# Dealing out the gate units of a two-branch token mixer anew

### What does this kernel compute?

```python
h = rmsnorm(x, g_mix[l])
proj = h @ w_in[l]
q_sb, k_sb, v_sb, q_dl, k_dl, v_dl, gate_pre = jnp.split(proj, split_points, axis=-1)
gates = jax.nn.sigmoid(gate_pre + b_gate[l])
g_sb, g_dl = gates[..., :D_MODEL], gates[..., D_MODEL:]
y_sb = stick_breaking_attention(split_heads(q_sb, SB_HEADS), split_heads(k_sb, SB_HEADS),
                                split_heads(v_sb, SB_HEADS))          # 8 heads of 64
y_sb = merge_heads(y_sb) @ w_sb_out[l]
y_dl = dilated_window_attention(rope(split_heads(q_dl, DIL_Q_HEADS)), # 12 query heads, 4 key heads
                                rope(split_heads(k_dl, DIL_KV_HEADS)),
                                split_heads(v_dl, DIL_KV_HEADS))
y_dl = merge_heads(y_dl) @ w_dil_out[l]
x = x + (g_sb * y_sb + g_dl * y_dl) @ w_o[l]
```

### What was edited?

The fillers are dealt out in another order: three first-branch gates follow the first 17 projections, the remaining projections come next, then the other five gates with output units of the first attention between them, and at the end of the list four gates of the second branch with the last output units. The end loop, unrolled, holds the other four gates of the second branch and all eight dilated units. One more half unit stands before the first head, two more at the last head, one more in each of the first five dilated blocks. Keys come before queries in the projections. The gates take other places in memory, some in buffers that rope no longer needs, and the tanh of a gate that comes before the last head's suffix product is put off until after it.

```diff
-MIX_ORDER = ([("q", 0, 0), ("k", 0, 0), ("v", 0, 0), ("q", 1, 0), ("k", 1, 0), ("v", 1, 0),
-              ("rk", 0, 0), ("q", 2, 0), ("k", 2, 0), ("v", 2, 0), ("rq", 0, 0), ("rq", 0, 1),
-              ("q", 3, 0), ("k", 3, 0), ("rq", 0, 2), ("v", 3, 0), ("rv", 0, 0)]
-             + [("rk", 1, 0)] + [("rq", 1, g) for g in range(NG)] + [("rv", 1, 0)])
+PROJ = ([("k", 0, 0), ("q", 0, 0), ("v", 0, 0), ("k", 1, 0), ("q", 1, 0), ("v", 1, 0),
+         ("rk", 0, 0), ("k", 2, 0), ("q", 2, 0), ("v", 2, 0), ("rq", 0, 0), ("rq", 0, 1),
+         ("k", 3, 0), ("q", 3, 0), ("v", 3, 0), ("rq", 0, 2), ("rv", 0, 0)]
+        + [("rk", 1, 0)] + [("rq", 1, g) for g in range(NG)] + [("rv", 1, 0)])
+FIRST = 17
+EARLY_GATES = 3
+EARLY_DL = 4
+MIX_ORDER = (PROJ[0:FIRST] + [("gate", m, 0) for m in range(EARLY_GATES)] + PROJ[FIRST:] + [("sb", 0, 0)]
+             + [u for m in range(EARLY_GATES, KD) for u in (("gate", m, 0), ("sb", m - EARLY_GATES + 1, 0))]
+             + [("gdl", 0, 0), ("sb", 6, 0), ("gdl", 1, 0), ("sb", 7, 0), ("gdl", 2, 0), ("gdl", 3, 0)])
+END_ORDER = [("gdl", 4), ("dil", 0), ("dil", 1), ("dil", 2), ("gdl", 5), ("dil", 3), ("dil", 4), ("gdl", 6),
+             ("dil", 5), ("dil", 6), ("gdl", 7), ("dil", 7)]
 FFN_A = 0
 MIX = 2 * NF + len(CHUNKS) * KD
-MIX_UNITS = len(MIX_ORDER)
-GATE = MIX + MIX_UNITS
-END = GATE + 2 * KD
-WO = END + 2 * KD
+END = MIX + len(MIX_ORDER)
+WO = END + len(END_ORDER)
 FFN_B = WO + KD
 UNITS = FFN_B + 2 * NF + len(CHUNKS) * KD
-SB_FILL = ((3, 1), (1, 1), (4, 1), (2, 2), (4, 1), (3, 1), (2, 2), (1, 1))
-DL_FILL = (2,) * 16
+SB_FIRST = 5
+SB_FILL = ((3, 1), (1, 1), (4, 1), (2, 2), (4, 1), (3, 1), (2, 2), (3, 1))
+DL_FILL = (3,) * 5 + (2,) * 11
...
-GATE_COLS = ((0, 1024), (1024, 512))
-END_COLS = ((0, 1024), (1024, 256))
+GATE_COLS = {"gate": slice(0, 1024), "sb": slice(1024, 1536)}
+END_COLS = {"gdl": slice(0, 1024), "dil": slice(1024, 1280)}
...
-              for half in (("Us",) if u >= GATE and (u - GATE) % 2 else ("Ua", "Ub"))]
+              for half in (("Us",) if unit_kind(u)[0] == "sb" else ("Ua", "Ub"))]
+    tanhs = []
+
+    def tanh():
+        while tanhs:
+            s.append(("tanh", tanhs.pop(0)))
 
     def fill(n):
         for _ in range(n):
             half, u = halves.pop(0)
             s.append((half, u))
 
-            if MIX < u <= GATE and half == ("Ub" if MIX_ORDER[u - 1 - MIX][0] in ("rq", "rk") else "Ua"):
+            if is_proj(u - 1) and half in ("Us", "Ub" if unit_kind(u - 1)[0] in ("rq", "rk") else "Ua"):
                 s.append(("fin", u - 1))
-            if half == "Ub" and u >= GATE:
+            if half == "Ub" and unit_kind(u)[0] in ("gate", "gdl"):
                 s.append(("gate", u))
+                tanhs.append(u)
+                if ("suffix", 2 * SB_PAIRS - 1) in s:
+                    tanh()
             if half == "Us":
                 s.append(("merge", u))
 
     fill(2)
     s.append(("norm", 1))
-    fill(4)
+    fill(SB_FIRST)
...
-                unused = sb("unused", [P, 4616], F32, att)
-                gsb_tiles = sb("gsb_tiles", [P, KD, SEQ], F32, att)
+                unused = sb("unused", [P, 1544], F32, att)
+                gd_tiles = sb("gd_tiles", [P, EARLY_DL, SEQ], F32, att)
+                unused2 = sb("unused2", [P, 3584], F32, att)
+                gsb_tiles = sb("gsb_tiles", [P, EARLY_GATES, SEQ], F32, att)
...
-            return gsb_tiles[:, KD - 1 - m, :]
+            if m < EARLY_GATES:
+                return gsb_tiles[:, m, :]
+            return (rope2[:, 0, :], rope2[:, 1, :], roped[:], cos[:], sin[:])[m - EARLY_GATES]
+
+        def gate_at(u):
+
+            what, m = unit_kind(u)[0:2]
+            if what == "gate":
+                return gsb(m)
+            return gd_tiles[:, m, :] if m < EARLY_DL else gdl[:, m % 2, :]
...
-                elif kind == "gate":
-
+                elif kind == "tanh":
+
+                    what, m, _ = unit_kind(w)
                     act.wait_ge(acc_read[w % RING], reads(w, 0) + 1)
                     act.wait_ge(hbias_made, 1)
-                    m = (w - GATE) // 2
-                    act.activation(gsb(m), gsb(m), ACT.Tanh, scale=0.5,
-                                   bias=hbias[:, 0, m:m + 1]).then_inc(gate_done, 1)
+                    act.activation(gate_at(w), gate_at(w), ACT.Tanh, scale=0.5,
+                                   bias=hbias[:, int(what == "gdl"), m:m + 1]).then_inc(gate_done, 1)
...
-            for i in range(KD // 4):
-                for j in range(8):
-                    v = END + 8 * i + j + 2
-                    split_hi(v, 0, unit_width(v))
-                    m = 4 * i + j // 2
-                    if j % 2 == 0:
-                        act.wait_ge(acc_read[(END + j) % RING], reads(END + j, 2 * i) + 1)
-                        act.activation(gdl[:, j // 2 % 2, :], gdl[:, j // 2 % 2, :], ACT.Tanh, scale=0.5,
-                                       bias=hbias[:, 1, m:m + 1]).then_inc(gate_done, 1)
-                    else:
-                        act.wait_ge(merge_step, m + 1)
-                        act.activation(mg_hi[:, m, :], part[:, 0, :], ACT.Copy, scale=0.5).then_inc(mg_hi_done, 1)
+            for u in range(END, WO):
+                what, m = unit_kind(u)
+                split_hi(u + 2, 0, unit_width(u + 2))
+                if what == "gdl":
+                    act.wait_ge(acc_read[u % RING], reads(u, 0) + 1)
+                    act.activation(gate_at(u), gate_at(u), ACT.Tanh, scale=0.5,
+                                   bias=hbias[:, 1, m:m + 1]).then_inc(gate_done, 1)
+                else:
+                    act.wait_ge(merge_step, m + 1)
+                    act.activation(mg_hi[:, m, :], part[:, 0, :], ACT.Copy, scale=0.5).then_inc(mg_hi_done, 1)
...
+            for u in range(END, WO):
+                what, m = unit_kind(u)
+                s = u % RING
+                split_lo(u + 2, 0, unit_width(u + 2))
+                dve.wait_ge(unit_done, u + 1)
+                if what == "gdl":
+                    dve.tensor_tensor(gate_at(u), acc[s][:], rstd[:], ALU.mult).then_inc(acc_read[s], 1)
+                else:
+                    tile = gate_at(END + END_ORDER.index(("gdl", m))) if m >= EARLY_DL else gd_tiles[:, m, :]
+                    dve.wait_ge(gate_done, m + (KD + 1))
+                    dve.scalar_tensor_tensor(part[:, 1, :], tile, 1.0, acc[s][:], ALU.add,
+                                             ALU.mult).then_inc(acc_read[s], 1)
+                    dve.wait_ge(acc_read[s], reads(u, 0) + 1)
+                    if m:
+                        dve.wait_ge(mg_lo_done, m)
+                    dve.tensor_tensor(part[:, 0, :], gsb(m), part[:, 1, :], ALU.add).then_inc(merge_step, 1)
+                    dve.wait_ge(merge_step, m + 1)
+                    dve.wait_ge(mg_hi_done, m + 1)
+                    dve.scalar_tensor_tensor(mg_lo[:, m, :], part[:, 0, :], 0.5, mg_hi[:, m, :].bitcast(F32),
+                                             ALU.mult, ALU.subtract).then_inc(mg_lo_done, 1)
...
-            with pe.Fori(0, KD // 4) as i:
-                for j in range(0, 8, 2):
-                    unit(END + j, 2 * i, xg, K8)
-                    if j == 0:
+            for u in range(END, WO):
+                what, m = unit_kind(u)
+                if what == "gdl":
+                    unit(u, 0, xg, K8)
+                else:
+                    if m == 0:
                         pe.wait_ge(ys_done, 2 * (SB_PAIRS + DL_PAIRS))
-                    unit(END + j + 1, 2 * i, yd, K8[0:DL_PAIRS])
+                    unit(u, 0, yd, K8[0:DL_PAIRS])
```

More of the change, by code:

```diff
@@ L84, in chunk_base, with unit_kind, is_proj @@
     return base + sum(2 * n + KD for _, n in CHUNKS[:c])
+def unit_kind(u):
+    return MIX_ORDER[u - MIX] if u < END else END_ORDER[u - END]
+def is_proj(u):
+    return MIX <= u < END and unit_kind(u) in PROJ
 def unit_width(u):
@@ L93, in unit_width @@
                 return n * P
[L94 to L97, removed]
+    if MIX <= u < WO:
+        return {"sb": SB_PAIRS * P, "dil": DL_PAIRS * P}.get(unit_kind(u)[0], KD * P)
     return KD * P
@@ L174, in mix_kind, with nth @@
     return MIX_ORDER[u - MIX]
+def nth(u):
+    return PROJ.index(mix_kind(u))
 def through(*units):
-    return max(MIX_ORDER.index(u) for u in units) + 1
+    return max(PROJ.index(u) for u in units) + 1
 ROPES = [u for u in FINS if mix_kind(u)[0] in ("rq", "rk")]
@@ L399, in reads @@
         def reads(u0, i):
-            n = len([u for u in range(u0 % RING, u0, RING) if not MIX <= u < GATE])
+            n = len([u for u in range(u0 % RING, u0, RING) if not is_proj(u)])
             return n + i
@@ L457, in _ @@
             ffn(FFN_A, A["w13a"], A["w2a"], True)
[L458 to L462, removed]
+            for u in range(MIX, END):
+                what, m, _ = unit_kind(u)
+                if is_proj(u):
+                    load(u, 0, A["wmix"][nth(u)])
+                elif what == "gdl":
```

(54 more changed lines are left out.)

### What does the profiler show before the change?

How to read it: one execution, slowest core, us unless ns; L and a number is a source line. 1 busy time by engine, 2 the same in 40 slices (tenths; PEclk the granted TensorE clock), 3 DMA queues, 4 the chain that set the end, 5 groups by cost and what they waited for, 6 DMA issues and landing times.

```text
span 1125.3 us, 15594 instructions
## 1 busy us (share of the span) xinstructions
PE 1101.4 (98%) x6033; PEld 943.5 (84%) x6033; DVE 770.2 (68%) x1090; ACT 543.7 (48%) x870; POOL 2.7 (0%) x6
## 2 busy tenths in 40 slices
PE   8999999999999999999999999999999999999996
PEld 6888899988998788877777778788898899889985
DVE  7876378745868778678765556667774578637864
ACT  6554155523644456567755543425552355415642
POOL 0000000000000000000000000000000000000000
PEclk9999999999999999999999999999999999999999
DMA  8323233332324212111112113422233323333222
GB/s 295 96 75 113 75 113 113 113 94 94 93 73 131 79 39 75 56 38 53 51 57 75 52 57 96 142 94 94 90 104 106 95 94 113 94 94 113 82 68 75
DMA packets 34295, 103.18 MB, mean 92 GB/s; under 512 B 4144, under 2 KB 7472, under 8 KB 34224
## 3 DMA queue, kind: packets, MB, share of 16 engines
q1 hardware_dynamic: 34224, 102.21, 28.9%
HBM read 100.10 MB, written 2.10 MB: 91 GB/s over the span
## 4 chain that ended last, share of the span: by engine, by line
PE 85%; DVE 6%; ACT 4%; issue 3%; SPq 1%; DMA 1%; POOL 0%; POOLq 0%; DVEq 0%; ACTq 0%
PE acc_pair L1208 24%; PE acc_pair L1209 24%; PE acc_pair L1210 24%; PE pair_bank L1208 2%; PE pair_bank L1210 2%; PE pair_bank L1209 2%; DVE w_lo L785 1%; PE bank L1208 1%; PE bank L1210 1%; PE bank L1209 1%; ACT rope L646 1%; ACT w_hi L487 1%; DMA w_raw<-in_w13a 1%; PE bank L1216 1%; PE bank L1218 1%
## 5 line engine op out<-in xcount | busy, mean ns | idle before, releaser
L1208 PE MATMUL acc_pair<-xg_hi,w_hi 128*128 128x512 f32 (+1 forms) x693 | 265.5, 383 | 1.5 <-DVE w_lo L1016 1.5
L1209 PE MATMUL acc_pair<-xg_lo,w_hi 128*128 128x512 f32 (+1 forms) x693 | 259.8, 375 | 0.0
L1210 PE MATMUL acc_pair<-xg_hi,w_lo 128*128 128x512 f32 (+1 forms) x693 | 259.1, 374 | 0.0
L487 ACT ACTIVATE w_hi<-w_raw 128x1024 fp32r<-128x1024 f32 (+3 forms) x159 | 154.3, 976 | 147.9 <-PE acc_pair L1210 147.3
L785 DVE TENSOR_TENSOR w_lo<-w_raw,w_hi 128x1024 fp32r<-128x1024 f32 (+3 forms) x159 | 178.6, 1126 | 42.3 <-ACT w_hi L487 41.3
L1210 PEld LDWEIGHTS acc_pair<-xg_hi,w_lo 128*128 128x128 f32 x693 | 130.5, 188 | 24.6
L1208 PEld LDWEIGHTS acc_pair<-xg_hi,w_hi 128*128 128x128 f32 x693 | 130.8, 189 | 23.1 <-issue 2.8
L1209 PEld LDWEIGHTS acc_pair<-xg_lo,w_hi 128*128 128x128 f32 x693 | 131.0, 189 | 19.9 <-issue 0.7
L1210 PE MATMUL acc_pair<-hid_hi,w_lo 128*128 128x512 f32 x352 | 138.8, 394 | 0.0
L1209 PE MATMUL acc_pair<-hid_lo,w_hi 128*128 128x512 f32 x352 | 138.2, 393 | 0.0
L1208 PE MATMUL acc_pair<-hid_hi,w_hi 128*128 128x512 f32 x352 | 136.9, 389 | 0.0
(11 more groups left out here) (220 smaller groups left out, 2059.7 us busy)
## 6 DMA issues: line engine op xcount, KB each, us to landing
w_raw<-in_w13b SPq DMA_DIRECT2D x44, 512.0 KB, 3.6
w_raw<-in_w13a SPq DMA_DIRECT2D x40, 512.0 KB, 3.8
w_raw<-in_wmix SPq DMA_DIRECT2D x22, 512.0 KB, 3.5
w_raw<-in_w2a SPq DMA_DIRECT2D x16, 512.0 KB, 3.6
w_raw<-in_w2b SPq DMA_DIRECT2D x16, 512.0 KB, 3.5
w_raw<-in_wgate SPq DMA_DIRECT2D x8, 512.0 KB, 3.5
w_raw<-in_wend SPq DMA_DIRECT2D x8, 512.0 KB, 3.5
w_raw<-in_wo SPq DMA_DIRECT2D x8, 512.0 KB, 3.5
```

Of the source, the lines that this page charges most:

```text
L487: act.activation(w_hi[:, s, 0:width], w_raw[:, s, 0:width], ACT.Copy).then_inc(whi_done, 1)
L1208: pe.matmul(o, w_h, r_h, start=first, stop=False, skip_group_check=check)
L1209: pe.matmul(o, w_h, r_l, start=False, stop=False, skip_group_check=check)
L1210: return pe.matmul(o, w_l, r_h, start=False, stop=last, skip_group_check=check)
```

### How fast was the old version?

| what | value |
|---|---|
| time, median of 3 runs | 1127.26 us (1125.91 to 1127.86) |
| the profiled execution: its own time, its span | 1127.22 us, 1125.3 us |
| granted TensorE clock, mean | 0.997 |
| busy share PE, PEld, DVE, ACT | 98%, 84%, 68%, 48% |
| chain that ended last, by engine | PE 85%, DVE 6%, ACT 4%, issue 3% |
| w_hi on ScalarE (L487), w_lo on VectorE (L785), x159 each, mean | 976 ns, 1126 ns |

### What was predicted before the run?

TensorE was taken to bound the kernel, with the same matmuls before and after, so only its idle time could change: 1127.3 - 4 + 0.5 + 7, rounded down for overlap to 1130 us, range 1125.5 to 1133.5.

### What happened to the run time?

Run time went up by 0.89%.

| what | before | after |
|---|---|---|
| time, median of 5 runs | 1127.26 us (1125.91 to 1129.17) | 1137.30 us (1137.14 to 1138.10) |
| the profiled execution: its own time, its span | 1127.22 us, 1125.3 us | 1137.14 us, 1135.3 us |
| granted TensorE clock, mean | 0.997 | 0.993 |
| busy share PE, PEld, DVE, ACT | 98%, 84%, 68%, 48% | 97%, 83%, 68%, 48% |

The ratio is 1.0089 with a 95% interval of 1.0075 to 1.0103: slower by 10 us, above the range of the prediction. Four marks in the two traces cut the span into stages. A stage that got or lost half units changes by 12 x 0.229 us = 2.75 us for each (three halves more, five more, eight fewer); the last column takes that away.

The account below looks back on a forecast made before the run.

Parts of the forecast that it names:

- The step that forecast 7 us for the end: End loop and output projection: TensorE waits about 2 us ahead of each of three gates, 1 us at the output projection.
- The 32 us: End loop behind the first gate: VectorE needs some 32 us for merges, weight splits and gates, against TensorE's 27.7 us.
- The reason given for the waits: End loop: the split of each later gate's weights stands behind a merge or a tanh, about 2 us per gate.
- the gain of about 4 us in the front of the mixer: First dilated blocks and first attention: extra halves win back nearly all of 2.4 and 1.4 us of TensorE's waits.
- The longer wait ahead of the last product: Last product with the values: the 1.5 us wait stays, perhaps 0.5 us longer, as a tanh precedes the last probabilities' split.
- the rounding: Whole kernel: the sum 1127.3 - 4 + 0.5 + 7 was rounded down a little for overlap, to 1130 us.

### Why the direction was right and the size wrong

**The main cause of the 10 us is the changed end loop, where eight merges on VectorE and ScalarE stand against four gates on TensorE.** With the end loop put back to eight gates in alternation and the numbers of fillers of before, and the new order of the list kept, the kernel took 1127.74 us, 0.14% above before; with the end alone changed it took 1136.85 us, 0.87% above. With each merge 0.5 us lighter (its sum leaves out the first branch in 480 of 512 columns) and the weights split one step earlier, it took 1132.65 us against 1138.08 with the whole merge, so the chain of merges and not something else holds TensorE there. A third of that chain is not VectorE's work: from the first gate's product to the last merge it took 39.0 us in the changed kernel, and in 12.9 of them VectorE waited for ScalarE.

**The step that forecast 7 us for the end held.** It put VectorE's chain behind the first gate at 32 us against TensorE's 27.7 and saw waits ahead of three gates and at the output projection. The 32 us were too few: they left out 6.7 us of VectorE's waits for the high halves of weights, 1.74 of them behind each of three tanhs. The traces show 5.2 us of waits of TensorE for split weights, 1.0 us more at the output projection (1.3 against 0.3), and 1.6 us at half clock behind the wait ahead of the last product; the end loop and the output projection lost 7.6 + 1.1 = 8.7 us of the 10. The waits are counted from modelled ends of matmuls; from start to start the 5.2 us are 6.3 (at the first, a matmul starts at 694.92 and the next at 697.68, where 0.229 us is usual), and with them the terms cover the 8.7. The reason given for the waits, the place of the splits in the queue, was only the smaller part: with the splits taken one step earlier the waits fell from 6.5 to 4.4 us, and the clock, which then fell behind two of them, took that back, so that the time did not fall. The Trainium skill, "TensorE: Matmul & The Clock Gate", section "Architectural detail: the array is 16× 32×32, not 1× 128×128", says that the queues of ScalarE and VectorE are strictly first in, first out. The trace agrees: the split of the second gate's weights starts at 696.40, behind the merge's last instruction at 695.52.

**The step that failed is the gain of about 4 us in the front of the mixer.** It expected that a half unit more in each of the first dilated blocks gives back the 2.4 us that TensorE waited for the probabilities, and two more at the last head the 1.4 us ahead of a suffix product. The wait for the probabilities grew to 3.6 us instead, and a stretch at half clock behind it cost 1.5 us. The half was put ahead of the scaling of the probabilities, so a roped projection ended right ahead of it; its chain on VectorE and ScalarE (in the second block from 549.59 to 554.19 us, then 0.7 us for the first attention's output) ran first, and TensorE had one half unit (2.75 us) and a set of scores behind it. A filler brings its own work for the engines that make the probabilities. With the half put behind the scaling that wait was 1.4 us and the half clock behind it was gone; the kernel took 1135.83 us, 0.83% above before, where the whole change is 0.89% above: not clear of the noise. The first attention did give back 2.7 us, but mostly at its first scores, where a wait of 0.7 us and the half clock behind it went. At its end the 1.4 us went, but waits of 1.3 and 0.6 us came up before it.

**The longer wait ahead of the last product was foreseen and under-sized:** 0.9 us instead of 0.5. The tanh is its cause: with the tanh behind the transposes the wait was 1.46 us, as before.

**Not in the sum at all was the clock.** Two stretches at half clock cost 1.5 and 1.6 us in the changed mixer, where the mixer of before had one. Put together, the measured terms are -2.7 + 3.5 + 7.6 + 1.1 + 0.6 = 10.1 us, where the prediction had -4 + 0.5 + 7 and rounded to 2.7. Of the 7.4 us between them the front of the mixer makes 4.3 (0.8 lost instead of 3.5 won), the end 1.7, the rounding 0.8 and the tail 0.6. The 0.6 us in the tail go along with a clock that fell earlier there (to 0.50 from 1126 us, 9 us ahead of the end; before, from 1121 us, 4 us ahead of it).

### What carries over to other kernels?

Moving TensorE's work out of a stage moves the cover away from the other engines' work that stays there: add up what each engine has left per stage, with its waits on its partners, before dealing work out anew. A filler is not only matmuls; what it makes the other engines do lands in their queues, and it should land behind the chain that is being waited for. When TensorE waits for one engine's chain, less work in the chain shortens the wait: here 0.5 us less in each of eight merges took 2.7 of 4.4 us away. The one other order of the splits that was run took 2.1 of 6.5 us off the waits and nothing off the time. Whether an order that puts other work into VectorE's 12.9 us of waits for ScalarE would do more was not run.

### What did the runs show of the hardware?

A wait of some 2 us can cost nearly twice its length. Behind waits of 2.5 and 2.4 us in the changed kernel, and of 1.9 and 2.5 us in the end loop with earlier splits, the granted clock went from 2.4 to 1.2 GHz, and 512-column matmuls started every 0.43 us instead of every 0.229, which cost another 1.5 to 1.6 us each time. The length of the wait alone does not decide: behind the 2.4 us wait ahead of the second gate the changed kernel kept 1.00, and with the wait ahead of the last product shortened to 1.46 us the fall came behind the second gate's wait instead; before the change a wait of 0.7 us ahead of the first scores had one behind it. So the gain of a shortened wait can be lost behind the next one: with the moved tanh, and with the extra half put behind the scaling, the clock fell behind the wait ahead of the second gate, each seen in one profiled execution. The Trainium skill, "TensorE: Matmul & The Clock Gate", section "Wait — 56ns, not 53.3ns?", gives 426.7 ns from start to start at the low clock for 512 columns and 215.7 ns at the high one. The trace agrees at the low clock (0.43 us); at the high one it shows 0.229 us.
